# Delta net: the triangle's inverse in two diagonal blocks of half a tile, and earlier splits of weights in the odd layer

### Which function is being tuned?

```python
def gated_delta_chunked(q, k, v, g, beta, s0):
    ...
    lmat = jnp.where(strict, jnp.einsum('bhncd,bhnsd->bhncs', kb, k) * decay, 0.0)
    rhs = jnp.concatenate([vb, kb * jnp.exp(gc)[..., None]], axis=-1)
    sol = lax.linalg.triangular_solve(lmat, rhs, left_side=True, lower=True, unit_diagonal=True)
    u, w = sol[..., :dv], sol[..., dv:]
    ...
# 4 heads, key and value width 128, 512 tokens and 256 of context, two directions
```

### What does the change do?

The doubling now runs only inside the two diagonal 64x64 blocks of each head's triangle, for the levels 2 to 32. Block b sits in partitions 64b to 64b+63 and its product writes the same partitions of the bank, so each step is eight 64x64 products in place of four 128x128 ones, and the drains cover 256 columns in place of 512. The transpose instruction becomes a product with the identity. Level 64 fills the off-diagonal block with three steps of four 64x64 products, and the diagonal blocks are copied into the full XT by ScalarE while VectorE zeroes the empty quarter. In the odd layer, `lo_upto` and `hi_upto` calls are made earlier.

```diff
@@ dn_pe
+        def halves(use, f):
+            ap = self.psum(pe, use)
+            for h in range(4):
+                for b in range(2):
+                    last = f(self.half(b), slice(h * 64, h * 64 + 64), ap[self.half(b), h * 64:h * 64 + 64])
+            last.then_inc(*done("psum_full", use))
...
-            for s in self.LEVELS:
+            for s in self.LEVELS[:-1]:
                 pe.wait_ge(*(on("dn_xt1", i) if s == 2 else on("dve_drain", ("dn_y", i, s // 2))))
-                four(("dn_x", i, s), lambda h, o: pe.tr(o, w["XT"][:, h, :], ident))
+                halves(("dn_x", i, s), lambda r, c, o: pe.mm(o, XT[r, c], ident[r, r]))
...
-                four(("dn_u", i, s), lambda h, o: pe.mm(o, ct[:, h * P:(h + 1) * P], w["X"][:, h, :]))
+                halves(("dn_u", i, s), lambda r, c, o: pe.mm(o, ct[r, c], X[r, c]))
...
-                four(("dn_y", i, s), lambda h, o: pe.mm(o, w["U"][:, h, :], w["XT"][:, h, :]))
+                halves(("dn_y", i, s), lambda r, c, o: pe.mm(o, U[r, c], XT[r, c]))
...
+            ap = self.psum(pe, ("dn_x", i, 64))
+            for h in range(4):
+                c = slice(h * 64, h * 64 + 64)
+                last = pe.mm(ap[one, c], XT[one, c], ident[one, one])
...
+                last = pe.mm(ap[two, c], off[:, c], X[one, c])
...
+                last = pe.mm(ap[one, c], U[two, c], XT[two, c])
...
+            pe.wait_ge(*on("dn_xt_diagonal", i))
+            pe.wait_ge(*on("dn_xt_zero", i))
@@ dn_dve
-                v.tt(fl(w["XT"]), fl(w["XT"]), self.bank(("dn_y", i, s)), ALU.subtract).then_inc(...)
+                v.tt(XT, XT, self.bank(("dn_y", i, s))[:, 0:256], ALU.subtract).then_inc(...)
...
+            v.memset(w["XT"][two, :, one], 0.0).then_inc(*done("dn_xt_zero", i))
...
+            v.ts(w["XT"][one, :, two], c4(self.bank(use)[one, 0:256]), -1.0, None, ALU.mult).then_inc(*done("dve_drain", use))
@@ dn_act
-                a.act(fl(w["X"]), self.bank(use), ACT.Copy).then_inc(*done("act_drain", use))
+                a.act(X[r, :], self.bank(use)[r, 0:256], ACT.Copy).then_inc(*done("act_drain", use))
...
+                if s == 64:
+                    for r in (one, two):
+                        a.act(w["XT"][r, :, r], XT[r, :].rearrange("p (h j) -> p h j", h=4), ACT.Copy)
+                    a.last.then_inc(*done("dn_xt_diagonal", i))
@@ odd_dve
             for f in during:
+                self.lo_upto(v, "%s%d" % f)
                 next(work)
                 fill(*f)
...
             for f in between:
+                self.lo_upto(v, "%s%d" % f)
                 next(work)
                 fill(*f)
@@ odd_act
             fill(*during[0])
+            self.hi_upto(a, "%s%d" % during[1])
             q_high(half, order, 0)
             fill(*during[1])
             fill(*during[2])
             self.hi_upto(a, f"hyi_{half}_{order}_0")
+            self.hi_upto(a, "%s%d" % between[0])
             q_high(half, order, 1)
```

More of the change, by code:

```diff
@@ L85 @@
           "dn_consts": [("dnsum", 8 * 8), ("dnmean", 4 * 4), ("tri0", P), ("tri1", P), ("after0", P), ("after1", P),
-                        *[(f"lev{d}_{s}", P) for d in range(2) for s in (1, 2, 4, 8, 16, 32, 64)]]}
+                        ("ident64", 64), *[(f"lev{d}_{s}", 64) for d in range(2) for s in (1, 2, 4, 8, 16, 32)]]}
 CAT = {}
@@ L143, in shape_constants @@
     c["after0"], c["after1"] = 1 - c["tri0"], 1 - c["tri1"]
[L144 to L149, removed]
+    j = np.arange(64)
+    c["ident64"] = (i[:, None] % 64 == j[None, :]).astype(float)
+    for s in (1, 2, 4, 8, 16, 32):
+        same = (i[:, None] % 64 // (2 * s)) == (j[None, :] // (2 * s))
+        first, first_j = (i // s) % 2 == 0, (j // s) % 2 == 0
+        c[f"lev0_{s}"] = (same & first[:, None] & ~first_j[None, :]).astype(float)
+        c[f"lev1_{s}"] = (same & ~first[:, None] & first_j[None, :]).astype(float)
     return {g: np.ascontiguousarray(np.concatenate([c[n] for n, _ in names], 1).astype(np.float32))
@@ L2429, with half, dn_flat, dn_halves @@
     LEVELS = (2, 4, 8, 16, 32, 64)
+    @staticmethod
+    def half(b):
+        return slice(64 * b, 64 * b + 64)
+    def dn_flat(self, d, name):
+        return self.x[:, 4 * d + ("lt", "X", "XT", "U").index(name), :]
+    def dn_halves(self, d):
+        x, t = self.dn_flat(d, "X"), self.dn_flat(d, "XT")
+        return x[:, 0:256], x[:, 256:512], t[:, 0:256], t[self.half(d), 256:512]
     def dn_pe(self, pe):
@@ L2440, in four @@
             last.then_inc(*done("psum_full", use))
+        def halves(use, f):
[4 more added lines that the diff above has]
+            last.then_inc(*done("psum_full", use))
         def steps(d, t, n):
             w, i = self.dn_w[d], (d, n)
+            X, XT, _, off = self.dn_halves(d)
+            U, one, two = self.dn_flat(d, "U"), self.half(d), self.half(1 - d)
             kt = self.dn_kc[:, :, t * P:(t + 1) * P] if t < 2 else self.dn_k[:, :, (t - 2) * P:(t - 1) * P]
@@ L2468, in steps @@
                 pe.wait_ge(*on("dn_ct", i, s))
-                four(("dn_u", i, s), lambda h, o: pe.mm(o, ct[:, h * P:(h + 1) * P], w["X"][:, h, :]))
+                halves(("dn_u", i, s), lambda r, c, o: pe.mm(o, ct[r, c], X[r, c]))
                 yield
                 pe.wait_ge(*on("act_drain", ("dn_u", i, s)))
-                four(("dn_y", i, s), lambda h, o: pe.mm(o, w["U"][:, h, :], w["XT"][:, h, :]))
+                halves(("dn_y", i, s), lambda r, c, o: pe.mm(o, U[r, c], XT[r, c]))
                 yield
+            pe.wait_ge(*on("dve_drain", ("dn_y", i, 32)))
+            ap = self.psum(pe, ("dn_x", i, 64))
+            for h in range(4):
+                c = slice(h * 64, h * 64 + 64)
+                last = pe.mm(ap[one, c], XT[one, c], ident[one, one])
+            last.then_inc(*done("psum_full", ("dn_x", i, 64)))
+            yield
+            pe.wait_ge(*on("act_drain", ("dn_x", i, 64)))
+            ap = self.psum(pe, ("dn_u", i, 64))
+            for h in range(4):
+                c = slice(h * 64, h * 64 + 64)
+                last = pe.mm(ap[two, c], off[:, c], X[one, c])
+            last.then_inc(*done("psum_full", ("dn_u", i, 64)))
+            yield
+            pe.wait_ge(*on("act_drain", ("dn_u", i, 64)))
+            ap = self.psum(pe, ("dn_y", i, 64))
+            for h in range(4):
+                c = slice(h * 64, h * 64 + 64)
+                last = pe.mm(ap[one, c], U[two, c], XT[two, c])
+            last.then_inc(*done("psum_full", ("dn_y", i, 64)))
+            yield
+            pe.wait_ge(*on("dn_xt_diagonal", i))
+            pe.wait_ge(*on("dn_xt_zero", i))
             pe.wait_ge(*on("dve_drain", ("dn_y", i, 64)))
@@ L2526, in dn_dve @@
         fl = lambda ap: ap.rearrange("p h j -> p (h j)")
-        m4 = lambda n: self.const(n).unsqueeze(1).to_broadcast([P, 4, P])
+        m4 = lambda n: self.const(n).unsqueeze(1).to_broadcast([P, 4, 64])
+        c4 = lambda ap: ap.rearrange("p (h j) -> p h j", h=4)
         h4 = lambda use: self.bank(use).rearrange("p (h j) -> p h j", h=4)
@@ L2532, in steps @@
             qt = t >= 2
+            _, XT, lt, off = self.dn_halves(d)
+            one, two = self.half(d), self.half(1 - d)
             last, b0, c = (P - 1 if d == 0 else 0), 8 + d * 4, w["cols"]
@@ L2549, in steps @@
             v.wait_ge(*on("psum_full", ("dn_bb", i)))
-            v.tt(fl(w["lt"]), self.bank(("dn_bb", i)), fl(w["lt"]), ALU.mult).then_inc(*done("dve_drain", ("dn_bb", i)))
+            beta = h4(("dn_bb", i))
+            for r in (one, two):
+                v.tt(c4(lt)[r, :, :], beta[r, :, r], w["lt"][r, :, r], ALU.mult)
+            v.tt(c4(off), beta[one, :, two], w["lt"][one, :, two], ALU.mult).then_inc(*done("dve_drain", ("dn_bb", i)))
             yield
             v.wait_ge(*on("dve_drain", ("dn_bb", i)))
-            v.tt(w["XT"], w["lt"], m4(f"lev{d}_1"), ALU.mult)
+            v.tt(c4(XT), c4(lt), m4(f"lev{d}_1"), ALU.mult)
             v.settle()
-            v.tt(w["XT"], m4("ident"), w["XT"], ALU.subtract).then_inc(*done("dn_xt1", i))
-            for s in self.LEVELS:
+            v.tt(c4(XT), m4("ident64"), c4(XT), ALU.subtract).then_inc(*done("dn_xt1", i))
+            for s in self.LEVELS[:-1]:
                 free = tmp.take(("dn_ct", i, s))
@@ L2559, in steps @@
                     v.wait_ge(*on(*free))
-                v.tt(tmp.at(("dn_ct", i, s))[:, :].rearrange("p (h j) -> p h j", h=4), w["lt"], m4(f"lev{d}_{s}"),
-                     ALU.mult).then_inc(*done("dn_ct", i, s))
+                v.tt(c4(tmp.at(("dn_ct", i, s))[:, 0:256]), c4(lt), m4(f"lev{d}_{s}"), ALU.mult).then_inc(*done("dn_ct", i, s))
                 tmp.free_on(("dn_ct", i, s), "psum_full", ("dn_u", i, s))
@@ L2566, in steps @@
                 v.wait_ge(*(on("dn_xt1", i) if s == 2 else on("dve_drain", ("dn_y", i, s // 2))))
-                v.tt(fl(w["XT"]), fl(w["XT"]), self.bank(("dn_y", i, s)), ALU.subtract).then_inc(*done("dve_drain", ("dn_y", i, s)))
```

(20 more changed lines are left out.)

### What did one profiled run look like?

One profiled execution on the slowest core, in us unless ns is written; L12 is line 12 of the kernel. 1 busy time (PEld: TensorE's weight loads), 2 busy tenths in 40 slices (PEclk: granted clock), 3 DMA queues, 4 the chain that ended last, 5 costly groups with the idle time before them and its releaser, 6 DMA issues.

```text
span 3525.4 us, 37156 instructions
## 1 busy us (share of the span) xinstructions
PE 3215.8 (91%) x15078; PEld 2522.1 (72%) x15078; DVE 1914.1 (54%) x2652; ACT 1195.4 (34%) x1779; POOL 218.6 (6%) x195
## 2 busy tenths in 40 slices
PE   7999998999999999998889999699889898988886
PEld 5787766678786688874468888576568886767674
DVE  5546566555553443445758564525454444367774
ACT  4323334332332222233532222435533332332332
POOL 1000100000010000010010000000002121100001
PEclk9999999999999899998999999899989998979998
DMA  3333222243332132330034443331110001223321
GB/s 116 125 110 115 91 90 78 80 129 108 110 101 93 60 107 81 100 104 30 1 106 169 174 171 114 103 96 37 62 30 1 1 1 42 84 102 102 107 91 72
DMA packets 87026, 307.87 MB, mean 87 GB/s; under 512 B 8744, under 2 KB 22568, under 8 KB 84553
## 3 DMA queue, kind: packets, MB, share of 16 engines
q1 hardware_dynamic: 86856, 305.50, 26.8%
HBM read 290.79 MB, written 14.68 MB: 87 GB/s over the span
## 4 chain that ended last, share of the span: by engine, by line
PE 55%; DVE 9%; ACT 4%; issue 2%; POOL 0%; DMA 0%; POOLq 0%; DVEq 0%; ACTq 0%
PE bank L322 53%; PE bank L325 2%; DVE x_tiles L331 1%; DVE w_lo L331 1%; DVE hy_U L331 1%; ACT h_hi L328 1%; DVE tmp L339 1%; DVE hy_T L331 1%; ACT w_hi L328 1%; DVE rms L345 0%; ACT L328 0%; DVE rstd L345 0%; DVE h_lo L339 0%; DVE h_lo L331 0%; DVE rstd L331 0%
## 5 line engine op out<-in xcount | busy, mean ns | idle before, releaser
L322 PE MATMUL bank<-h_lo,w_hi 128*128 128x512 f32 x2504 | 1037.1, 414 | 138.7 <-DVE w_lo L331 88.7
L322 PE MATMUL bank<-h_hi,w_hi 128*128 128x512 f32 x2504 | 1012.9, 405 | 0.0
L322 PE MATMUL bank<-h_hi,w_lo 128*128 128x512 f32 x2504 | 1012.0, 404 | 0.0
L322 PEld LDWEIGHTS bank<-h_lo,w_hi 128*128 128x128 f32 x2504 | 483.8, 193 | 330.2 <-issue 142.2
L331 DVE TENSOR_TENSOR w_lo<-w_raw,w_hi 128x1024 fp32r<-128x1024 f32 (+1 forms) x426 | 550.4, 1301 | 283.7 <-ACT w_hi L328 275.5
L322 PEld LDWEIGHTS bank<-h_hi,w_lo 128*128 128x128 f32 x2504 | 483.9, 193 | 119.5
L322 PEld LDWEIGHTS bank<-h_hi,w_hi 128*128 128x128 f32 x2504 | 484.9, 194 | 112.6 <-issue 3.4
L328 ACT ACTIVATE w_hi<-w_raw 128x1024 fp32r<-128x1024 f32 (+1 forms) x426 | 458.9, 1093 | 212.3 <-PE bank L322 143.5
L331 DVE TENSOR_TENSOR tmp<-bank,rstd 128x512 f32<-128x512 f32 x96 | 66.2, 690 | 314.7 <-PE bank L322 314.7
L328 ACT ACTIVATE x_tiles<-bank 128x512 f32<-128x512 f32 x204 | 121.6, 597 | 263.2 <-PE bank L322 134.5
L331 POOL TENSOR_TENSOR rms<-rms,square 128x512 f32<-128x512 f32 x63 | 81.3, 1290 | 1727.5 <-ACT square L328 1727.5
(11 more groups left out here) (374 smaller groups left out, 4295.1 us busy)
## 6 DMA issues: line engine op xcount, KB each, us to landing
w_raw<-in_ffn_gate SPq DMA_DIRECT2D x88, 512.0 KB, 4.3
w_raw<-in_ffn_up SPq DMA_DIRECT2D x88, 512.0 KB, 3.6
w_raw<-in_ffn_down SPq DMA_DIRECT2D x64, 704.0 KB, 4.2
w_raw<-in_dft_f SPq DMA_DIRECT2D x24, 512.0 KB, 3.6
w_raw<-in_e_mod SPq DMA_DIRECT2D x24, 512.0 KB, 3.7
w_raw<-in_o_mod SPq DMA_DIRECT2D x24, 512.0 KB, 3.7
w_raw<-in_e_na SPq DMA_DIRECT2D x20, 512.0 KB, 3.6
w_raw<-in_e_dn SPq DMA_DIRECT2D x20, 512.0 KB, 3.6
```

The lines of the kernel that those rows point to most:

```text
L322: return self.issue(lambda e: e.matmul(out, lhs, rhs, start=start, stop=stop, **kw))
```

### What were the times without the change?

| | |
|---|---|
| median of 3 runs | 3534.81 us (3530.66 to 3535.01) |
| profiled execution, its own time | 3527.18 us |
| its span | 3525.4 us |
| PE busy | 3215.8 us, 91% |
| PEld busy | 2522.1 us, 72% |
| DVE busy | 1914.1 us, 54% |
| ACT busy | 1195.4 us, 34% |
| chain that ended last, by engine | PE 55%; DVE 9%; ACT 4% |

### Did it help?

The kernel now needs 2.6% less time.

| | before | after |
|---|---|---|
| median | 3534.56 us (3530.66 to 3535.01, 4 runs) | 3441.31 us (3435.38 to 3442.63, 4 runs) |
| ratio | | 0.9735, 95% interval 0.9718 to 0.9752 |
| profiled execution, its own time | 3527.18 us | 3435.38 us |
| its span | 3525.4 us | 3433.6 us |
| delta net, first cumulated gate to last norm product | 358.7 us | 290.4 us |

The kernel is 93 us faster. In the two profiled executions, whose spans differ by 91.8 us, 68.3 us of it lie in the delta net and 25.9 us in the odd layer; the stages ahead of the delta net are 3.1 us longer in the new trace, and 0.7 us comes off the end.

What follows compares the result with a forecast made beforehand. The prediction took TensorE to fill most of each delta net level and to wait for low weight parts in the odd rounds. From 3534.8 us it took 25 us and 28 us, giving 3482 us, range 3435 to 3520 us.

Steps and rivals of the forecast that it cites:

- both mechanisms: Delta net: smaller products that overlap where tiles alternate, 25 us less; odd layer: low weight parts split ahead, 28 us less.
- I put a 16-record step at 0.7 us: Delta net: a step of 16 small records, partly overlapping, takes TensorE 0.7 us; six of them are 4.2 us.
- A level becomes 0.8 us less, times 30: Delta net: a level of both directions goes from 5.34 to some 4.5 us, 25 us less over 30 levels.
- Level 64 saves 9 us, the copies and small operations take 9 back: Delta net, level 64: half the products save about 9 us; diagonal copies and extra small operations take some 9 us back.
- TensorE's share against the chain: Delta net level: six TensorE steps are 4.2 us, and one direction's chain of three steps and three drains about as long.
- The odd layer: 28 us forecast: Odd rounds: splitting ahead removes most of TensorE's 34.4 us wait, part returns as a wait on VectorE's chain; 28 us less.
- The way to slower: Delta net: small products do not overlap, each record keeps 0.116 us, a level takes 11 us, near 3675 us; chance 0.08.
- the forecast's milder case: Delta net: records run serially at half the duration, about 0.06 us each, and the kernel ends near 3515 us, still faster.

### Why was the prediction right, and where its sum was off?

The forecast was 3482 us (3435 to 3520) with 0.88 for faster; measured were 3441 us, 6 us above the range's lower end. Direction and both mechanisms held. The odd layer was sized well; the delta net gave more than twice the 25 us forecast.

**The main cause.** 65 of the 93 us come from the delta net: with the odd layer put back as it was, the kernel took 3467.1 us. A level of the doubling has three steps for each of the two directions, and a drain behind each step; a product leaves two records in the trace. The larger part of the gain is that two 64x64 products on opposite quadrants of the array run at the same time. A record follows the one before by 0.028 us where quadrants alternate; with every product on one quadrant (the other block's part of the inverse left uncomputed) it took 0.058 us at full clock and 0.107 us at half clock. So a step of 16 small records takes TensorE 0.45 us in place of 0.92 us, and a level of both directions 3.53 us in place of 5.34 us. Changing only the order, four heads of one block and then four of the other, made the level 4.34 us and cost 27 of these us; keeping to one quadrant made it 10.24 us and the kernel 3641.8 us, slower than before the change. The small size by itself would gain nothing: 96 records of 0.058 us are 5.6 us a level, by estimate, more than the 5.34 us before. The Trainium skill, TensorEngine Tiling (Array Packing), section Tiling Modes, says that different tiles can load weights and multiply in parallel; by that rule, the traces agree.

The other part, once TensorE no longer fills a level, is the narrower drains. ScalarE's took 0.60 us and take 0.38, VectorE's 0.69 and 0.42. With one of the three put back to 512 columns, the level went from 3.53 to 3.75 us. All three would make it some 0.7 us longer, by estimate from these durations, out of the 1.8 us that a level gained; no run put back all three.

**The step that failed is a size:** "I put a 16-record step at 0.7 us". It measured 0.45 us. The 0.7 us came from four records of 64-row tiles in the attention, 0.083 us each, too few to show the pace of a stream. The drains and latencies around it were sized right: 3 x (0.45 + 0.28 + 0.43) us and 0.05 us for the longer VectorE operation are the 3.53 us. With 0.45 for 0.7 us the forecast level of 4.5 us would have come to 3.7 us.

**"A level becomes 0.8 us less, times 30".** At full clock it is 1.8 us less. And at the first level of each tile, which starts behind a pause with a granted clock of 0.50 to 0.78 in either kernel, the saving is larger still: over the six rounds of both directions the first levels went from 51.3 to 30.6 us. The next four levels of the six rounds went from 128.3 to 85.2 us. Together that is 64 us where 25 were forecast.

**"Level 64 saves 9 us, the copies and small operations take 9 back".** From the start of level 64 to the product behind it, 5.34 us became 4.16 us in five rounds and 4.60 us in one: net 6.6 us over six rounds where nothing was forecast. The copies of the diagonal run beside the chain more than forecast. The three sums make 70 us; the stage gained 68.3, so some 2 us were given back elsewhere in it, which was not attributed.

**TensorE's share against the chain.** The six steps on TensorE and the chain of one direction (three steps, three drains) were both forecast at about 4.2 us a level. TensorE's issue is 2.7 us, so the chain alone sets the level. Making one drain 0.22 us longer made the level 0.22 us longer, the stage 9.7 us and the kernel's median 6 us. The Trainium skill, TensorEngine Tiling (Array Packing), section Performance Considerations, warns that tiling speeds TensorE but not the emptying of PSUM. The traces agree: three drains, with their latencies, are 2.2 of the 3.53 us.

**The odd layer: 28 us forecast.** The earlier splits alone took the kernel from 3532.6 to 3504.7 us, 28 us. TensorE's waits for low weight parts fell from 34.4 to 3.5 us, and, as forecast, part came back as a wait for the chain to the inverse transform: 14.1 us for the low parts of the spectral products. The waits net 17 us of the 26 us of the stage. 8.4 us are busy time of TensorE, 295.9 us before and 287.6 after for the same number of records, beside a mean granted clock of 0.92 and 0.96. Before, TensorE stood still eight times for 3.7 to 4.8 us in these rounds and the clock fell to 0.50 each time; after, it fell at four waits of 2.4 us. No run changed the clock alone.

**The way to slower** (small products that don't overlap and keep a full record's 0.116 us, near 3675 us) did not happen, yet something close exists: on one quadrant the kernel took 3641.8 us. The price came by another way. A record without overlap is not a full one's 0.116 us but half, 0.058 us, as the forecast's milder case had it (0.06 us); but the clock stayed at its lower level and nearly doubled it.

### What carries over to other kernels?

Where a matrix is block diagonal, put its blocks on opposite quadrants and alternate between them product by product; the order of issue is part of the gain (here 27 of 65 us). Judge a row of short records by the distance of their starts, since their busy time holds the last one's latency: TensorE looked 97% busy while issuing for three quarters of the time, and the drains were the bound. Weight splits that stand behind long vector work can be made ahead as far as slots allow, and what comes back is the next wait in the chain (here nearly half of what was removed).

### What did the runs show of the hardware?

The clock stayed down under a TensorE that was busy without a gap. With all small products on one quadrant, PE was busy for 20.00 of 20.00 us and the granted clock was 0.50, 1.2 GHz. It had been 1.00 at the first records of the first level, behind 2.5 us without work, and fell to 0.50 while they went on. With the same number and size of products in the alternating order, the clock was 0.51 in the first level of a tile (2714 to 2720 us), 0.88 in the next 4 us and 1.00 in the 10 us behind them; with the blocks in turn it went the same way, 0.51, 0.88 and 1.00. The Trainium skill, TensorE: Matmul & The Clock Gate, Part 1, says that the default state is throttled and activity releases it. The run on one quadrant shows that unbroken activity on a quarter of the array did not; what of it was wanting, these runs don't tell.

Opposite quadrants wrote the same bank without loss: with the two blocks on two banks in place of one (one block's part of the inverse then not computed) the records stood at the same 0.028 us, and the level at 3.53 us. The Trainium skill, TensorEngine Tiling (Array Packing), section Restrictions and Gotchas, says that different row tiles cannot access the same PSUM bank simultaneously. No cost of that is seen here, and the measurement decides.

Products of different steps overlap too. With the blocks in turn, records of the next step on the free quadrant stood between those of the step before, and a record cost 0.045 us, less than the 0.058 us of one quadrant alone.
